# A state-space readout with its operands swapped, smaller readout tables, and its result turned on chip

## Chip, cores and metric

One Trainium2 chip, eight cores, one launch. The time is device microseconds of the slowest core. Each core computes 128 of the 1024 output tokens (OWN = 128); nothing is exchanged between cores, so each core also computes the state-space inputs of all 256 context and 1024 latent tokens.

## The reference, cut to what matters

```
h    = rmsnorm(x) * (1 + scale) + shift          # adaLN; the same for ctx
proj = h @ in_w                                  # -> u_pool | u_ssm | z
S5, 64 groups of 16 channels, 64 complex states, two directions:
  a_bar = exp(lam * dt);  b_bar = (a_bar - 1) / lam * b
  h_t = a_bar * h_{t-1} + b_bar @ u_t            # forward and backward scans
  y   = Re(C h)_fwd + Re(C h)_bwd
y    = gelu(y + d_skip * u_ssm)
y1, y2 = split(y @ glu_w + glu_b);  ssm_out = y1 * sigmoid(y2)
mix  = (concat(pool_out, ssm_out) * silu(z)) @ out_w
out  = rmsnorm(x + gate * mix) * final_g
```

All in fp32. pool_out is a multi-scale box-mean mixer.

## The kernel before, in words

Five engines run programs of their own, ordered by semaphores; each queue is in order.

**Ahead of the loop.** adaLN vectors (L525), the RMS norm, and the projection of all 1280 tokens on the state-space columns by split fp32 matmuls (L485 to L487). The projection goes to DRAM (u_scr) and comes back as X[(t h), group, chunk]: tokens are cut in chunks of L = 8, and a chunk's 8 tokens x 16 channels fill the 128 partitions. NC = 160 chunks make 10 slots of OC = 16; the last slot is the core's own.

**Quads and batches.** The 64 groups are done four at a time (GQ = 4, a quad q, 16 of them); four quads make a batch (QB = 4, four batches). Per quad:
- GpSimd builds ET (L1448 to L1461, six large operations at L1459 to L1461), the columns of powers of a_bar times b_bar, and BZ and DZ (L1467 to L1471).
- turn_e (TensorE, L638) transposes ET to PSUM, e_evict (ScalarE, L868) copies it to E. turn_e(q+1) waits for s_read(q): both use PSUM banks 0 to 3.
- states (TensorE, L647): each chunk's contribution to the state, real and imaginary, 160 columns.
- slots (VectorE, L1257 to L1277): multiplies these by WT (L1263, L1264), copies the own slot to Sown (L1269, which ends in s_read), reduces each slot (L1273) and stores Ls.
- readout_tables (VectorE, L1234 to L1252): F, the powers 0 to 8 (JP = 9) of a_bar times C, real and imaginary, two sign changes and six operations.
- strips (TensorE, L662, L666): F times BZ gives the taps of the direct part, for -7 to 7 steps; strip_evict (ScalarE, L862) copies them out, and lay_taps (SP, eight DMAs, L427) lays them as the Toeplitz matrix Mt.

After each fourth quad, scan (VectorE, L1279 to L1310) takes the ten slots and the own chunks to the states H at the own chunks' borders, with the rotations R that GpSimd makes in turns.

**Readout** (TensorE, L670 to L685). Per group three matmuls: Mt with the own X, and F real and imaginary with H. The 128-wide matrix is the stationary operand, 16 chunks are the moving columns, out is y[(t h), chunk] in PSUM bank 5. It waits for hs_ready, and sends quad_read, for which SP's lay_taps (Mt ring of 4), VectorE's tables (F ring of 7) and ScalarE's load_x (X ring of 7) wait. For batch b it runs in quads 4b+5 and 4b+6, one part of a quad's four groups at a time between fill units; the last batch runs in one piece behind four output units.

**gelu** (ScalarE, L871) evicts y and stores it in eight DMAs to y_scr (L879); at the end SP loads it as yT_in (L412) and ScalarE copies it into token order (L917), yT, for the GLU (L617).

**Fill units.** TensorE's time in the loop is filled with matmuls that need nothing of it: z (L579), pool (L589), pool_mix (L601), turns (L555), placed by a planner: FILL_BEFORE and STRIP_AT say how many stand ahead of turn_e(q+1) and behind strips(q). By it quads 5, 10 and 13 have one unit between states(q) and turn_e(q+1), and 6, 9 and 14 have none. Weights come by SP in units of 1 MB (L385, L389), a ring of three, in the end six; SP interleaves them with lay_taps, in order. The first unit of the end's further slots waits for s_done of the last quad. Behind the loop: output units (L627), the last readout, output units, GLU bias and units (L613, L617), output units, last norm.

## Time and profile before

| what | us |
|---|---|
| median of two runs (880.25 to 895.98) | 888.11 |
| the profiled execution's own time | 892.45 |
| its span on the slowest core, core 2 | 890.7 |
| spans of the eight cores | 824.8 to 890.7 |
| the loop over quads, from the projection's end to states(15) | about 413 to 739 |

Instructions carry the line of the kernel; PE is TensorE, PEld its weight load, DVE VectorE, ACT ScalarE, POOL GpSimd, SP the DMA issuer. An fp32 matmul shows as two records. The granted clock is a share of TensorE's full speed. The chain of waits names at each moment what the end depended on.

### The profile page before, as it was taken

Reading aid. Unit: us, or ns where it says so; the run is one execution under the profiler, and the core shown is the slowest. Engines: PE = TensorE matmul, PEld = TensorE weight load, DVE = VectorE, ACT = ScalarE, POOL = GpSimd, SP = SyncE. Lnnn points to the kernel's source line nnn. Section 1 sums busy time; section 2 is a strip of 40 time slices with the busy share of each in tenths; the row PEclk is TensorE's granted clock in tenths of the full one; section 3 lists DMA queues with packets and bytes.
Section 4 is the critical chain, followed back from the end, with each engine's and each line's share of the span. In section 5 each row is a group of like instructions: output and inputs, shape, how many; then the busy total and the mean of one; then the engine's idle time right before and its main releaser. Section 6 shows DMA issues by size and latency. Waiting matters only on the chain.

```text
span 890.7 us, 11005 instructions; the slowest of 8 cores (824.8 to 890.7 us)
## 1 busy us (share of the span) xinstructions
PE 728.1 (82%) x4240; PEld 501.8 (56%) x4240; DVE 560.9 (63%) x799; ACT 198.1 (22%) x359; POOL 298.7 (34%) x391
## 2 busy tenths in 40 slices
PE   1566878769799999995767569889986996999994
PEld 0012555448577778884544248647965984764441
DVE  5325576834678898995597986698849867000104
ACT  2603130323433343331111111212130121010011
POOL 1000000000233444466898948556754800000000
PEclk9976989997788888898787766676667666667898
DMA  8987859643777853174453424483457206956941
GB/s 252 333 276 240 246 176 284 216 131 77 201 226 219 257 150 97 36 236 109 101 188 107 157 69 133 117 221 105 126 141 193 77 19 172 267 178 182 341 157 47
DMA packets 108030, 152.72 MB, mean 171 GB/s; under 512 B 27717, under 2 KB 81989, under 8 KB 106057
## 3 DMA queue, kind: packets, MB, share of 16 engines
q1 hardware_dynamic: 86794, 136.82, 51.1%
q10 hardware_dynamic: 19456, 6.82, 3.6%
q0 software_dynamic: 1728, 8.39, 2.9%
q8 instruction: 33, 0.54, 0.3%
q14 instruction: 19, 0.16, 0.1%
HBM read 136.79 MB, written 11.01 MB: 166 GB/s over the span
## 4 chain that ended last, share of the span: by engine, by line
PE 53%; DVE 18%; DMA 14%; POOL 8%; SPq 3%; issue 2%; ACT 0%; DVEq 0%; POOLq 0%; ACTq 0%
DMA ada_buf<-in_ada_mod 8%; PE ps L485 6%; PE ps L486 6%; PE ps L487 6%; PE ps L627 4%; PE ps L617 4%; DMA y<-in_xT 3%; PE ps L579 3%; PE ps L647 3%; PE ps L683 3%; PE ps L682 3%; PE ps L589 3%; PE ps L681 2%; PE ps L510 2%; PE ps L638 2%
## 5 line engine op out<-in xcount | busy, mean ns | idle before, releaser
L485 PE MATMUL ps<-h_hi,w_hi 128*128 128x512 f32 (+1 forms) x384 | 151.2, 394 | 22.3 <-DVE h_lo L1103 19.8
L486 PE MATMUL ps<-h_lo,w_hi 128*128 128x512 f32 (+1 forms) x384 | 147.7, 385 | 0.0
L487 PE MATMUL ps<-h_hi,w_lo 128*128 128x512 f32 (+1 forms) x384 | 147.2, 383 | 0.0
L485 PEld LDWEIGHTS ps<-h_hi,w_hi 128*128 128x128 f32 x384 | 81.4, 212 | 48.3 <-issue 20.3
L487 PEld LDWEIGHTS ps<-h_hi,w_lo 128*128 128x128 f32 x384 | 81.5, 212 | 11.9
L486 PEld LDWEIGHTS ps<-h_lo,w_hi 128*128 128x128 f32 x384 | 81.6, 213 | 11.1
L638 PE MATMUL ps<-ident,ET 128*128 128x128 f32 x128 | 29.3, 406 | 67.1 <-DVEq L1271 41.6
L1103 DVE SCALAR_TENSOR_TENSOR h_lo<-y,mod,h_hi 128x1024 fp32r<-128x1024 f32 x48 | 73.9, 1539 | 0.0
L579 PE MATMUL ps<-w,h_own 128*128 128x512 f32 x128 | 69.8, 698 | 0.0
L868 ACT ACTIVATE E<-ps 128x256 f32<-128x256 f32 x64 | 19.4, 390 | 224.5 <-PE ps L638 217.3
L638 PEld LDWEIGHTS ps<-ident,ET 128*128 128x128 f32 x128 | 24.9, 221 | 72.5 <-issue 49.6
L1376 POOL DMA_DIRECT2D w_raw<-in_w_ssm x8 | 4.5, 558 | 171.0 <-PE ps L487 170.8
L525 PE MATMUL ps<-ada_buf,cs 128*2 128x256 f32 x512 | 42.2, 444 | 23.2 <-DMA ada_buf<-in_ada_mod 21.2
L627 PE MATMUL ps<-w,brT 128*128 128x512 f32 x96 | 53.2, 720 | 7.8 <-ACT brT L885 7.7
L1263 DVE TENSOR_TENSOR TV<-ps,WT 128x1280 f32<-128x1280 f32 x16 | 23.9, 1492 | 55.5 <-PE ps L647 54.9
L1336 DVE TENSOR_TENSOR sg<-ps,sg 128x512 f32<-128x512 f32 x2 | 1.4, 688 | 87.6 <-ACT sg L921 87.6
L772 ACT ACTIVATE h_hi<-y,mod 128x1024 fp32r<-128x1024 f32 x48 | 54.6, 1137 | 0.0
L647 PEld LDWEIGHTS ps<-X,E 128*128 128x128 f32 x256 | 44.8, 227 | 7.4 <-issue 7.0
L1273 DVE TENSOR_REDUCE sred<-TV 128x80 f32<-128x1280 f32 x32 | 46.1, 1481 | 2.3
L647 PE MATMUL ps<-X,E 128*128 128x160 f32 x256 | 46.1, 345 | 1.4 <-ACT E L868 1.4
L1461 POOL TENSOR_TENSOR ET<-TG 128x512 f32<-128x512 f32 x32 | 43.9, 1373 | 2.5
L1095 DVE TENSOR_TENSOR w_lo<-w_raw,w_hi 128x768 fp32r<-128x768 f32 x24 | 26.0, 1085 | 29.1 <-POOLq L1383 16.6
(239 smaller groups left out, 1318.8 us busy)
## 6 DMA issues: line engine op xcount, KB each, us to landing
ada_buf<-in_ada_mod SPq DMA_DIRECT2D x64, 512.0 KB, 7.0
gate_w<-in_ada_gate SPq DMA_DIRECT2D x32, 512.0 KB, 5.9
w<-in_w_z SPq DMA_DIRECT2D x32, 512.0 KB, 4.9
w<-in_out_w SPq DMA_DIRECT2D x32, 512.0 KB, 7.3
y<-in_xT SPq DMA_DIRECT2D x8, 1280.0 KB, 19.1
w<-in_w_pool SPq DMA_DIRECT2D x16, 512.0 KB, 5.0
w<-in_glu_w SPq DMA_DIRECT2D x16, 512.0 KB, 8.5
w_raw<-in_w_ssm SPq DMA_DIRECT2D x48, 128.0 KB, 4.0
```

The lines of the kernel that those rows point to most:

```text
L485: pe.matmul(dst, wh, ah, start=start, stop=False, skip_group_check=True)
L486: pe.matmul(dst, wh, al, start=False, stop=False, skip_group_check=True)
L487: return pe.matmul(dst, wl, ah, start=False, stop=stop, skip_group_check=True)
L525: mm = pe.matmul(ps[32 * q:32 * q + 2, 7, ADA], cs[:, k, :], ada_buf[n % 4][:, q, :], start=k == 0, stop=k == KT - 1)
L579: mm = pe.matmul(ps[:, 7, :], h_own[:, k, :], w[:, NB * kk:NB * (kk + 1)], start=k == 0, stop=k == KT - 1)
L627: mm = pe.matmul(ps[:, n, :], brT[:, i, :], w[:, NB * n:NB * (n + 1)], start=i == 0, stop=False)
L638: mm = pe.transpose(ps[:, g, 128 * ri:128 * (ri + 1)], ET[:, q % 2, ri, g, :, :].rearrange("p t h -> p (t h)"), ident[:, :])
L647: mm = pe.matmul(ps[:, g, NC * ri:NC * (ri + 1)], E[:, q % 2, g, ri, :], X[:, s, g, :], start=True, stop=True)
L772: act.activation(h_hi[s][:, TC:], y[:, k, TC:], ACT.Identity, bias=mod[:, 1, k, 0:1]).then_inc(sm("h_hi_ready"), 1)
L1103: STT(h_lo[s][:, TC:], y[:, k, TC:], mod[:, 1, k, 0:1], hi[:, TC:], ALU.add, ALU.subtract).then_inc(sm("h_ready"), 1)
L1273: e = dve.tensor_reduce(sred[:, i, :, :].rearrange("p g s -> p (g s)"), t.rearrange("p g s c -> p (g s) c"), AX.X, ALU.add)
L1461: link(TT(ET[:, s, ri, :, :, :], t0, t1, op))
```

## The change

1. F holds the powers 0 to 4 (JF = 5) rather than 0 to 8: six operations of 320 columns, no sign changes (the signs go into kap, e_evict and the operation). Powers 5 to 8 come from using states, and input matrices, that are already multiplied by the fourth power: scan makes Hm, the states and the states times the fourth power (six operations on 128 partitions in place of four on 64), and ScalarE lays them in H (lay_h); BZ gets two more blocks from ET; strips takes five pieces a group in place of three.
2. The readout is swapped: the states, or the own inputs padded with zeros (Xo, filled by ScalarE's keep_x, zeroed once), are stationary, 32 wide (two halves of the powers x 16 chunks), and 64 columns of Mt or F move. The four quads of a batch go to the PSUM partitions 0, 32, 64 and 96. Four terms, four groups, four quads: 64 matmuls. It runs in one piece, in quads 4b+5; the last batch behind three output units.
3. y does not go through DRAM: turn_y (TensorE, 16 matmuls with the identity, behind turn_e(q+1) of quads 4b+6, and behind the fourth output unit) turns it, y_out (ScalarE) writes yT.
4. The own slot stands at both ends of the PSUM row, so that the nine past slots are one block: slots and Ls have 9 slots rather than 10, and Sown is copied in four pieces rather than two.
5. The X ring goes from 7 to 3, with room for the own slot twice.

```diff
-JP = L + 1
+JF = L // 2 + 1
...
-XRING = 7
+XRING = 3
+KEEP = 8
...
-                        sp.wait_ge(sm("et_ready"), NQ)
+                        sp.wait_ge(sm("bz_ready"), NQ)
...
             def states(q):
                 s = q % XRING
-                pe.wait_ge(sm(f"x_quad{s}"), 16 * (q // XRING + 1))
+                pe.wait_ge(sm("x_kept"), q + 1)
                 pe.wait_ge(sm("e_evicted"), q + 1)
                 for g in range(GQ):
                     for ri in range(2):
-                        mm = pe.matmul(ps[:, g, NC * ri:NC * (ri + 1)], E[:, q % 2, g, ri, :], X[:, s, g, :], start=True, stop=True)
+
+                        mm = pe.matmul(ps[:, g, NC * ri:NC * (ri + 1)], E[:, q % 2, g, ri, :], X[:, s, g, OC * ri:OC * ri + NC], start=True, stop=True)
                 mm.then_inc(sm("s_done"), 1)
 
 
-            TAPS = ((0, 2, JP, SH), ((L - 1) * SH, 0, 1, 2 * SH), (L * SH, 1, L, 0))
+
+
+            TAPS = ((0, 2, JF, 4 * SH), (3 * SH, 1, JF, SH), (7 * SH, 0, 1, 2 * SH), (8 * SH, 1, JF, 0), (12 * SH, 1, JF - 1, 3 * SH))
 
             def strips(q):
                 pe.wait_ge(sm("f_ready"), q + 1)
@@ -667,48 +671,62 @@
                                    skip_group_check=True)
                 mm.then_inc(sm("strip_done"), 1)
 
-            def readout(b, first, last):
-                if first == 0:
-                    for s in range(2):
-                        pe.wait_ge(sm(f"m_loaded{s}"), 16 * L * QB // 2 * (b + 1))
-                    pe.wait_ge(sm("hs_ready"), b + 1)
-                    if b > 0:
-                        pe.wait_ge(sm("y_evicted"), b)
-                for i in range(GQ * first, GQ * last):
-                    q, g = QB * b + i // GQ, i % GQ
-                    s = q % FRING
-                    o = ps[:, 5, OC * i:OC * (i + 1)]
-                    pe.matmul(o, Mt[i // GQ][:, g, :], X[:, q % XRING, g, NC - OC:NC], start=True, stop=False, skip_group_check=True)
-                    pe.matmul(o, F[s][:, g, 0, SH:], H[:, i, 0, :], start=False, stop=False, skip_group_check=True)
-                    mm = pe.matmul(o, F[s][:, g, 1, SH:], H[:, i, 1, :], start=False, stop=True, skip_group_check=True)
-                    if g == GQ - 1:
-                        mm.then_inc(sm("quad_read"), 1)
...
+            def readout(b):
+                for x in range(2):
+                    pe.wait_ge(sm(f"m_loaded{x}"), 16 * L * QB // 2 * (b + 1))
+                pe.wait_ge(sm("hs_ready"), b + 1)
+                if b > 0:
+                    pe.wait_ge(sm("yT_ready"), b)
+
+
+                for g in range(GQ):
+                    for term in range(4):
+                        for n in range(QB):
+                            q = QB * b + n
+                            o = ps[32 * n:32 * (n + 1), 5, 64 * g:64 * (g + 1)]
+                            if term < 2:
+                                mm = pe.matmul(o, Xo[:, q % KEEP, g, OC * (1 - term):OC * (3 - term)], Mt[n][:, g, 64 * term:64 * (term + 1)],
+                                               start=term == 0, stop=False, skip_group_check=True)
+                            else:
+                                mm = pe.matmul(o, H[:, GQ * n + g, term - 2, :, :].rearrange("p a c -> p (a c)"), F[q % FRING][:, g, term - 2, SH:],
+                                               start=False, stop=term == 3, skip_group_check=True)
+                            if g == GQ - 1 and term == 3:
+                                mm.then_inc(sm("quad_read"), 1)
+
+            def turn_y(b):
+
+                pe.wait_ge(sm("y_evicted"), b + 1)
+                for t in range(L // 2):
+                    for n in range(QB):
+                        o = ps[64 * (n % 2):64 * (n % 2) + 64, 5, 128 * (n // 2):128 * (n // 2 + 1)].rearrange("p (a t c) -> p a t c", a=2, t=L // 2)
+                        mm = pe.matmul(o[:, :, t, :], yst[:, t, :, :].rearrange("p g h -> p (g h)"),
+                                       ident[:, 32 * n:32 * (n + 1)].rearrange("p (a c) -> p a c", a=2), start=True, stop=True, skip_group_check=True)
+                mm.then_inc(sm("y_turned"), 1)
 
             turn_e(0)
             for q in range(NQ):
 
                 states(q)
 
-                parts = {1: [0, 1], 2: [2, 3]}.get(q % QB, []) if q > QB else []
                 for u in range(FILL_BEFORE[q], STRIP_AT[q]):
                     unit(u)
-                    for part in parts[0:1]:
-                        readout(q // QB - 1, part, part + 1)
-                    parts = parts[1:]
-                for part in parts:
-                    readout(q // QB - 1, part, part + 1)
+                if q % QB == 1 and q > QB:
+                    readout(q // QB - 1)
                 if q + 1 < NQ:
                     turn_e(q + 1)
+                if q % QB == 2 and q > QB:
+                    turn_y(q // QB - 1)
                 strips(q)
                 for u in range(STRIP_AT[q], FILL_BEFORE[q + 1]):
                     unit(u)
 
-            for u in range(FILL, FILL + 4):
...
+            for u in range(FILL, FILL + 3):
                 unit(u)
-            readout(NBAT - 1, 0, QB)
+            readout(NBAT - 1)
+            unit(FILL + 3)
+            turn_y(NBAT - 1)
...
-                for g in range(GQ):
-                    e = act.activation(E[:, q % 2, g, :, :], ps[:, g, 0:256].rearrange("p (ri n) -> p ri n", ri=2), ACT.Copy)
+                for ri in range(2):
+                    e = act.activation(E[:, q % 2, :, ri, :], ps[:, 0:GQ, 128 * ri:128 * (ri + 1)], ACT.Copy, scale=1.0 - 2.0 * ri)
                 e.then_inc(sm("e_evicted"), 1)
+
+            def keep_x(q):
+                act.wait_ge(sm(f"x_quad{q % XRING}"), 16 * (q // XRING + 1))
+                if q >= KEEP:
+                    act.wait_ge(sm("quad_read"), q - KEEP + 1)
+                act.activation(X[:, q % XRING, :, 0:OC], X[:, q % XRING, :, NC:], ACT.Copy)
+                act.activation(Xo[:, q % KEEP, :, OC:2 * OC], X[:, q % XRING, :, NC:], ACT.Copy).then_inc(sm("x_kept"), 1)
 
             def gelu(b):
                 act.wait_ge(sm("quad_read"), QB * (b + 1))
                 if b > 0:
-                    act.wait_ge(sm("y_stored"), Y_DMAS * b)
-                act.activation(yst[:, :, :], ps[:, 5, 0:GB * OC].rearrange("p (g c) -> p g c", g=GB), ACT.Gelu_apprx_tanh).then_inc(sm("y_evicted"), 1)
-                act.wait_ge(sm("y_evicted"), b + 1)
-                y_rows = y_scr[GB * SH * b:GB * SH * (b + 1)].rearrange("(g h) t c -> t h g c", h=SH)
-                for t in range(L):
-                    act.dma_start(y_rows[t], yst[SH * t:SH * (t + 1), :, :]).then_inc(sm("y_stored"), 16)
+                    act.wait_ge(sm("y_turned"), b)
+                act.activation(yst[:, :, :, :], ps[:, 5, 0:256].rearrange("p (g t h) -> p t g h", g=GQ, t=L // 2), ACT.Gelu_apprx_tanh) \
+                    .then_inc(sm("y_evicted"), 1)
+
+            def lay_h(b):
+
+                act.wait_ge(sm("hm_ready"), b + 1)
+                if b > 0:
+                    act.wait_ge(sm("quad_read"), QB * b)
+                for x in range(2):
+                    act.activation(H[0:64, :, :, x, :], Hm[0:64, x, :, :, :], ACT.Copy)
+                    e = act.activation(H[64:128, :, :, 1 - x, :], Hm[64:128, x, :, :, ::-1], ACT.Copy)
+                e.then_inc(sm("hs_ready"), 1)
+
...
+            def y_out(b):
+                act.wait_ge(sm("y_turned"), b + 1)
+                act.activation(yT[:, 2 * b:2 * b + 2, :].rearrange("p k (c t) -> p k t c", t=L),
+                               ps[:, 5, 0:2 * OWN].rearrange("p (k t c) -> p k t c", k=2, t=L), ACT.Copy).then_inc(sm("yT_ready"), 1)
...
+            act.wait_ge(sm("own_zeroed"), 1)
+            keep_x(0)
             e_evict(0)
             for q in range(NQ):
                 units_out(FILL_BEFORE[q], STRIP_AT[q])
                 if q + 1 < NQ:
                     e_evict(q + 1)
+                    keep_x(q + 1)
+                if q % QB == 2 and q > QB:
+                    y_out(q // QB - 1)
                 strip_evict(q)
                 if q + 2 < NQ:
                     load_c(q + 2)
                     load_x(q + 2)
                 units_out(STRIP_AT[q], FILL_BEFORE[q + 1])
 
-                if q in (QB + 2, 2 * QB + 2, NQ - 1):
+                if q % QB == 0 and q > 0:
+                    lay_h(q // QB - 1)
+                if q % QB == 1 and q > QB:
                     gelu(q // QB - 1)
+            lay_h(NBAT - 1)
             gelu(NBAT - 1)
-
...
-                TS(cq[:, c, :, 1, :], cq[:, c, :, 1, :], -1.0, None, ALU.mult)
-                link(TS(cq[:, c, :, 2, :], cq[:, c, :, 0, :], -1.0, None, ALU.mult))
-                t0, t1 = (TV[:, i, 0:GQ * JP * SH].rearrange("p (g j h) -> p g j h", g=GQ, j=JP) for i in range(2))
+                t0, t1 = (TV[:, i, 0:GQ * JF * SH].rearrange("p (g j h) -> p g j h", g=GQ, j=JF) for i in range(2))
 
                 def cb(e):
-                    return cq[:, c, :, e:e + 1, :].broadcast_to([128, GQ, JP, SH])
+                    return cq[:, c, :, e:e + 1, :].broadcast_to([128, GQ, JF, SH])
 
                 def qb(ri):
-                    return pwq[:, :, ri, GQ * q:GQ * (q + 1)].rearrange("p j g -> p g j").unsqueeze(3).broadcast_to([128, GQ, JP, SH])
-                for ri, e0, e1 in ((0, 0, 1), (1, 1, 2)):
-                    TT(t0, cb(e0), qb(0), ALU.mult)
-                    link(TT(t1, cb(e1), qb(1), ALU.mult))
-                    link(TT(F[q % FRING][:, :, ri, :].rearrange("p g (j h) -> p g j h", j=JP), t0, t1, ALU.add))
+                    return pwq[:, :, ri, GQ * q:GQ * (q + 1)].rearrange("p j g -> p g j").unsqueeze(3).broadcast_to([128, GQ, JF, SH])
+
+                for ri, op in ((0, ALU.subtract), (1, ALU.add)):
+                    TT(t0, cb(0), qb(ri), ALU.mult)
+                    link(TT(t1, cb(1), qb(1 - ri), ALU.mult))
+                    link(TT(F[q % FRING][:, :, ri, :].rearrange("p g (j h) -> p g j h", j=JF), t0, t1, op))
...
-                src = ps[:, 0:GQ, 0:2 * NC].rearrange("p g (s c) -> p g s c", c=OC)
+                src = ps[:, 0:GQ, OC:2 * NC - OC].rearrange("p g (s c) -> p g s c", c=OC)
                 t0, t1 = (TV[:, i, :].rearrange("p (g s c) -> p g s c", g=GQ, c=OC) for i in range(2))
-                wr, wi = (WT[:, GQ * q:GQ * (q + 1), i, :].unsqueeze(2).broadcast_to([128, GQ, 2 * NSLOT, OC]) for i in range(2))
+                wr, wi = (WT[:, GQ * q:GQ * (q + 1), i, :].unsqueeze(2).broadcast_to([128, GQ, 2 * NPAST, OC]) for i in range(2))
                 TT(t0, src, wr, ALU.mult)
                 TT(t1, src, wi, ALU.mult)
 
                 g0 = GQ * (q % QB)
                 for rows, way in ((slice(0, 64), slice(None)), (slice(64, 128), slice(None, None, -1))):
-                    own = ps[rows, 0:GQ, 0:2 * NC].rearrange("p g (ri c) -> p g ri c", ri=2)[:, :, :, NC - OC:NC]
-                    e = dve.tensor_copy(Sown[rows, g0:g0 + GQ, :, :], own[:, :, :, way])
+                    for ri in range(2):
+                        own = ps[rows, 0:GQ, (2 * NC - OC) * ri:(2 * NC - OC) * ri + OC]
+                        e = dve.tensor_copy(Sown[rows, g0:g0 + GQ, ri, :], own[:, :, way])
...
+                    dve.wait_ge(sm("hs_ready"), b)
+
+                TT(Hm[:, 0, :, 0, :], u0[:, :, 0, :], u1[:, :, 1, :], ALU.add)
+                link(TT(Hm[:, 0, :, 1, :], u1[:, :, 0, :], u0[:, :, 1, :], ALU.subtract))
+                p4 = [pw[:, 4, ri, gs].unsqueeze(2).unsqueeze(3).broadcast_to([128, GB, 2, OC]) for ri in range(2)]
+                TT(u0, Hm[:, 0, :, :, :], p4[0], ALU.mult)
+                link(TT(u1, Hm[:, 0, :, :, :], p4[1], ALU.mult))
+                TT(Hm[:, 1, :, 0, :], u0[:, :, 0, :], u1[:, :, 1, :], ALU.add)
+                link(TT(Hm[:, 1, :, 1, :], u0[:, :, 1, :], u1[:, :, 0, :], ALU.subtract))
+                dve.sem_inc(sm("hm_ready"), 1)
...
+                for rows, c0, t in ((slice(0, 64), 3 * SH, 3), (slice(64, 128), 4 * SH, 4)):
+                    e = gp.tensor_copy(BZ[rows, s, :, :, c0:c0 + SH], ET[rows, s, :, :, t, :].rearrange("p ri g h -> p g ri h"))
+                link(e)
```

## Rows read from the trace of the kernel before

**Rows 1.** The cores: us from first to last instruction, mean granted clock.
```profile
...
core 2: 890.7 us, clock 0.782
```

**Rows 2.** The page: busy time by engine, and the chain that ended last.
```profile
...
PE 728.1 (82%) x4240; PEld 501.8 (56%) x4240; DVE 560.9 (63%) x799; ACT 198.1 (22%) x359; POOL 298.7 (34%) x391
...
PE 53%; DVE 18%; DMA 14%; POOL 8%; SPq 3%; issue 2%; ACT 0%; DVEq 0%; POOLq 0%; ACTq 0%
```

**Rows 3.** Stretches: us, then busy PE, PEld, DVE, ACT, POOL, granted clock, DMA.
```profile
...
413.00:473.00 60.00, 31.90 (x216) 21.74 (x216) 49.00 (x52) 11.07 (x30) 54.39 (x79) 0.73 0.49 133
520.00:573.00 53.00, 52.96 (x368) 40.50 (x368) 35.37 (x44) 10.24 (x27) 34.63 (x63) 0.68 0.39 107
573.00:603.00 30.00, 20.24 (x105) 11.20 (x104) 28.82 (x39) 2.50 (x8) 17.24 (x19) 0.71 0.85 229
768.00:787.00 19.00, 19.00 (x98) 19.00 (x97) 0.00 (x0) 0.07 (x1) 0.00 (x0) 0.54 0.81 272
```

**Rows 4.** Waits, 410 to 740 us: total us, times, longest.
```profile
...
POOL DZ L1467 <- PE ps L666: 66.8, 9, 13.0
```

**Rows 5.** Stretches of the seven readout parts: the first, the last, their sum.
```profile
...
535.43:543.71 8.28, 8.28 (x49) 8.28 (x49) 8.18 (x8) 0.00 (x0) 7.89 (x10) 0.61 0.12 26
...
767.57:786.89 19.32, 19.32 (x98) 19.02 (x98) 0.00 (x0) 0.00 (x0) 0.00 (x0) 0.55 0.81 271
sum 68.19, PE 68.19 PEld 67.89 DVE 47.58 ACT 1.09 POOL 30.32; mean PE 9.74 PEld 9.70 DVE 6.80 ACT 0.16 POOL 4.33
```

**Rows 6.** Chain, last readout: start, us, two of its pairs.
```profile
...
768.74 0.27 PE ps L681 x2
...
785.61 0.43 PE ps L681 x2
```

**Rows 7.** Order of time, TensorE, two turns with strips: start, us.
```profile
...
438.75 1.04 PE L638 MATMUL ps<-ident,ET 128*128 128x128 f32 x8
439.72 1.06 PE L662 MATMUL ps<-F,BZ 128*16 128x112 f32 x48
...
520.04 1.94 PE L638 MATMUL ps<-ident,ET 128*128 128x128 f32 x8 [18.19 <-DVEq L1271]
521.90 1.80 PE L662 MATMUL ps<-F,BZ 128*16 128x112 f32 x48
523.64 0.25 PE L666 MATMUL ps<-DZ,ident 16*16 16x16 f32 x8
```

**Rows 8.** Order of time: turn_e behind its wait; a ScalarE eviction.
```profile
...
576.77 1.94 PE L638 MATMUL ps<-ident,ET 128*128 128x128 f32 x8 [3.63 <-DVEq L1271]
...
501.88 0.60 ACT L854 ACTIVATE zs<-ps 128x512 f32<-128x512 f32 x1 [9.73 <-PE ps L579]
```

**Rows 9.** Order of time, boundary: VectorE, then GpSimd.
```profile
...
589.79 1.48 DVE L1310 TENSOR_TENSOR H<-TV 64x256 f32<-64x256 f32 x1
...
593.98 0.96 DVE L1240 TENSOR_SCALAR cq<-cq 128x64 f32<-128x64 f32 x1 [0.22 <-DVE H L1310]
...
595.07 0.76 DVE L1250 TENSOR_TENSOR TV<-cq,pwq 128x576 f32<-128x576 f32 x1
...
599.69 1.49 DVE L1263 TENSOR_TENSOR TV<-ps,WT 128x1280 f32<-128x1280 f32 x1
...
589.66 1.32 POOL L1461 TENSOR_TENSOR ET<-TG 128x512 f32<-128x512 f32 x1
...
593.55 1.33 POOL L1461 TENSOR_TENSOR ET<-TG 128x512 f32<-128x512 f32 x1
```

**Rows 10.** VectorE alone, the last scan's H, in order of time.
```profile
...
753.84 0.42 DVE L1309 TENSOR_TENSOR H<-TV 64x256 f32<-64x256 f32 x1
```

**Rows 11.** Chain, the end: load behind taps, output units, yT.
```profile
...
757.54 5.98 DMA w<-in_out_w
...
786.89 14.29 PE ps L627 x24
801.18 0.28 issue
```

102 lines of the change are left out of this document (48 added, 54 removed).

## Prediction, made before the changed kernel was run

> **What bounds the kernel now.** I read in this order. First the spans of all cores [rows 1]: core 2 sets the time, at a granted clock of 0.782. Then the page [rows 2]: TensorE is busy 82% of the span, and it holds 53% of the chain that ended last, VectorE 18%. An average hides the stages, so third the table by stretches [rows 3]. Up to about 413 us there is adaLN and the projection, which the change leaves alone. From 413 to 739 us run the sixteen quads of the state-space stage, then the end with the last readout, GLU and output projection. In 520 to 573 and 768 to 787 TensorE never rests. In 573 to 603 VectorE is busy 28.8 of 30 us and TensorE 20: the boundary between two batches, where slots(7), scan(1), readout_tables(8) and slots(8) follow each other while turn_e(9) waits for PSUM. So a batch has a TensorE part (some 53 us) and a VectorE part (some 30 us). GpSimd has room behind the first 60 us: nine of its waits for strips add up to 66.8 us [rows 4].
>
> Fourth, what the readouts cost [rows 5]. Seven stretches of matmuls from Mt and F (two parts for each of three batches, one undivided at the end) hold TensorE without a gap for 68.19 us; the last takes 19.32. [...]
>
> **The swapped readout.** Before: 48 matmuls a batch, 96 records, 128-wide weights, 16 columns. After: 64 matmuls, 128 records, the states or inputs as 32-wide weights, 64 columns of table moving, four quads side by side in four column groups. The trace has no such row. The nearest is the strip matmul, also 128 rows deep and in four column groups, 16-wide: 48 records in 1.80 us (0.0375 each) at the lower level and 1.06 us (0.022) at the upper [rows 7]. From below: 128 x 0.022 = 2.8 us. From above, if the groups did not overlap: a quarter of a 0.213 us record for the weights, 0.053, and for 64 moving columns half of what a turn of 128 takes at the lower level (1.94/8 = 0.24 [rows 7]), 0.12, together 0.17, so 22 us. I take 0.039 a record, nearest to the strips' lower level: 5.0 us a batch.
>
> [...]
>
> **Turning y on chip.** turn_y adds 16 matmuls (32 records) a batch, weights 64 wide. From below 32 x 0.022 = 0.7 us, from above 32 x 0.213 = 6.8 us (a 128-wide record [rows 6]). Taken: 0.07 a record, 2.2 us, nearer the strips because the weights are half as wide and only 32 columns move. It replaces 32 stores, one load and one copy, which lay beside output units: TensorE waited 0.28 us for yT [rows 11]. I count nothing for them. The last gelu has an output unit as cover, and y_out three more, which took 14.29 us [rows 11]; without these the GLU would wait for both.
>
> **Strips.** 24 matmuls become 40 (48 records, 80), narrower ones. The short DZ matmuls pass at 0.25/8 = 0.031 [rows 7]: 80 x 0.03 = 2.4 against 1.8, +0.6 us a quad; bounds 0 (80 x 0.022) and +1.2 (80 x 0.0375). Three of four quads in a batch lie on TensorE's path; the fourth is beside the VectorE part.
>
> **A new stall.** Before, readout parts stood in quads 5, 6, 9, 10, 13, 14 between states(q) and turn_e(q+1). turn_e waits for s_read(q), and slots takes 3.6 us for it: at 576.77, where nothing stands between, TensorE idles 3.63 us [rows 8]. Now the whole readout stands in 5, 9, 13. Quad 10 still has a pool unit ahead, 6 and 14 have nothing: +3.6 us each. (0 if the PSUM reads came at once; 6.5 if slots first had to wait out a table build of 2.9.)
>
> **VectorE's part.** Slots: 9 past slots for 10, so TV and sred by a tenth (about -0.15 for each of four), Sown in four copies for two (+0.2): -0.4, and 0 for its part up to s_read. Tables: 6 operations of 576 elements at 0.76 become 6 of 320; from 1.49 at 1280 and 0.76 at 576 [rows 9] an element costs 1.04 ns, so 0.49 each, -1.6 us, and the two sign changes (L1240 and L1241) go. Scan: four H operations on 64 partitions become six on 128. Alone one takes 0.42 [rows 10], in the boundary up to 1.48 [rows 9], each as long as the GpSimd operation beside it: VectorE and GpSimd take turns, and size hardly counts. The last of GpSimd's six ET operations starts at 593.55 and ends at 594.9; so the sixth H operation takes the place of L1240 in that row, ending near 595.3 (595.05 before). Net: -1.6 for tables, -0.4 slots, +0.2: -1.8 us a boundary. Bounds: -3.5 (all uncovered) and +2.6 (two more contended operations, tables contended too).
>
> **The rest.** lay_h on ScalarE: four copies of 512 elements, 0.60 each [rows 8], 2.4 us, queued behind strip_evict and, in quad 8, z_out: there TensorE reaches the readout 2.6 us after z is ready, so about +0.7 us once; elsewhere a fill unit covers it, and in the end 14 us of output units. Behind it in the queue stands gelu, which nobody needs soon. keep_x is two small copies ahead of strip_evict; the X ring of 3 still loads two quads ahead. GpSimd gets two more copies of about 0.4 a quad, covered by its waits [rows 4]; in the stretch from 413 us, where GpSimd is busy 54 of 60 us [rows 3], +2 is met by shorter contention with the tables: 0 (bounds -3, +3). On SP the tap DMAs wait for quad_read, which now comes at the end of a readout, 2 us later; strips(q+2) are 20 us away. The chain at 738 to 763 us (unit_load and three lay_taps, then a load of 5.98 us from 757.54 [rows 11]) stays: the last readout begins behind it, at about 763.5. After that a unit of 1.05 MB takes 3.9 us at the 272 GB/s of 768 to 787 [rows 3], and TensorE 4.8 us (14.29 for three), so weights don't become the wait.
>
> **The sum**, against this execution. Up to 520 us: a boundary -1.8, strips +0.6: -1.2. 520.04 to 603.28: readouts -15.95 + 5.0, turn_y +2.2, strips +1.8, stall +3.6, boundary -1.8: -5.2. To 687.67: -16.57 + 5.0 + 2.2 + 1.8 + 0.7 - 1.8: -8.7. To 738.65: -16.35 + 5.0 + 2.2 + 1.8 + 3.6: -3.8. The end: -19.32 + 5.0 + 2.2: -12.1. Together -31 us. The profiled execution took 892.45 us (span 890.7), so 861.5; it stands 4.3 us above the median shown, 888.11, which gives **857 us**.
>
> **Rivals.**
> Better: the readout passes at 0.025 (3.2 us), turn_y in 1.0, and the clock, no longer pulled down twice a batch, spares turn_e and strips half their lower-level price (1.94 and 1.80 against 1.04 and 1.06 [rows 7]), some 1.5 us a batch. 4 x (1.8 + 1.2) + 3 x 1.5 = 16: 841 us. For it: the upper level is held through units. Against: turn_e after a wait starts at the lower level. Chance 0.20.
> The VectorE part takes the gain: in the boundaries the six H operations and the six table operations all meet GpSimd, each lasting about 1.25 instead of 0.42 or 0.49. Then a boundary grows by 2.6 rather than shrinking by 1.8, and slots(6) and (14) start late by 2: 3 x 4.4 + 4 = 17: 874 us. For it: 1.48 in company against 0.42 alone. Against: near 595 us GpSimd stops and the tables run at 0.76 [rows 9]. Chance 0.17.
> Slower: the column groups don't overlap in the readout, 0.17 us a record, 22 us each: 4 x 17 = 68 more, 925 us. Zero is reached at 0.039 + 31/512 = 0.10 us a record. Against it the strips' 0.0375. Chance 0.05. A milder form of it, in which the swap saves TensorE nothing (the old 17 us a batch, 0.13 a record), would give 4 x 12 = 48 more, 905 us.
>
> **Chances.** Forecast 0.58, its own range 848 to 867; rivals as given. 2% is about what a measurement of this kernel can tell: the borders are 870.3 and 905.9. Faster: 0.58, 0.20 and a quarter of the 0.17: 0.82. Same 0.13, slower 0.05. The range takes in the better rival and the VectorE one: 836 to 877.
>
> **What would show it.** Readouts of 128 records in 4 to 6 us; turn_y 2 us behind turn_e of quads 6, 10, 14; a wait of TensorE of about 3.6 us on VectorE ahead of turn_e(7) and turn_e(15); boundary waits shorter by under 2 us; the last readout starting about 25 us after states(15) as before, and GLU 12 us sooner behind it. Wrong: readout records above 0.06 us, readout_tables operations above 1 us in the boundaries, or TensorE waiting for x_kept, hs_ready or GpSimd's bz.

## The result, and the profile after

In the first comparison the changed kernel took 830.9 us in the median, the kernel before 893.7: ratio 0.925 [0.919, 0.931], 62.8 us saved. The forecast was 857 against 888, 31 us, range 836 to 877. The time lies outside the range, on the fast side. In three later comparisons, on three chips, the same two kernels gave 0.961, 0.964 and 0.961, 30 to 35 us. So there are two questions: what the change itself gives, and why it looked twice as large the first time. Single executions, of either kernel, are some per cent longer when the cores of a die show a lower granted clock (e15, below: 888 and 892 us with one die at 0.76 to 0.79, 843 to 851 without); the later ratios come from executions without this, while most of the first comparison's had it.

The profiled execution of the changed kernel took 821.93 us, its slowest core 820.1. The cores, with their mean granted clock (before: [rows 1]):

```profile
core 3: 820.1 us, clock 0.851
...
core 7: 801.3 us, clock 0.888
```

The page (before: [rows 2]):

```profile
PE 629.2 (77%) x5008; PEld 424.1 (52%) x5008; DVE 542.1 (66%) x809; ACT 210.8 (26%) x378; POOL 302.5 (37%) x423
...
PE 43%; DVE 26%; DMA 15%; POOL 9%; issue 3%; SPq 2%; ACT 1%; DVEq 0%; POOLq 0%; ACTq 0%
```

TensorE runs 768 more records in 99 us less (part of it is the higher clock), and 10 points of the chain have left it. VectorE has taken 8 of them.

Order of time, TensorE, core 3, quads 5 and 6 (start, us): the forecast's steps in one place (before: [rows 5, 7, 8]).

```profile
529.70 0.43 PE L688 MATMUL ps<-Mt,Xo 128*32 128x64 f32 x16
529.95 0.41 PE L691 MATMUL ps<-F,H 128*32 128x64 f32 x16
...
531.29 0.41 PE L691 MATMUL ps<-F,H 128*32 128x64 f32 x16
531.63 1.09 PE L639 MATMUL ps<-ident,ET 128*128 128x128 f32 x8
532.65 1.08 PE L666 MATMUL ps<-F,BZ 128*16 128x48 f32 x80
...
544.88 1.88 PE L639 MATMUL ps<-ident,ET 128*128 128x128 f32 x8 [5.19 <-DVEq L1318]
546.70 1.87 PE L702 MATMUL ps<-ident,yst 128*64 128x32 f32 x32
```

From 529.70 to about 531.7 the whole readout of a batch passes: 128 records, 16 every 0.22 us, 0.0155 us each. The forecast said 5.0 us; it is 2.0. turn_y takes 1.87 (2.2 forecast). Eighty strip records take 1.08, as long as 48 did at the upper level [rows 7]: +0, not +0.6. Then turn_e(7) waits 5.19 us for VectorE where 3.6 was forecast.

The waits of TensorE for VectorE (total us, times, longest): the kernel before, core 2, 510 to 739 us; the changed one, 510 to 701 us; then the boundary into the third batch in both, in order of time.

```profile
PE ps L638 <- DVEq L1271: 35.9, 4, 18.2
```
```profile
PE ps L639 <- DVEq L1318: 67.4, 9, 19.4
```
```profile
603.28 1.94 PE L638 MATMUL ps<-ident,ET 128*128 128x128 f32 x8 [6.42 <-DVEq L1271]
```
```profile
587.88 1.94 PE L639 MATMUL ps<-ident,ET 128*128 128x128 f32 x8 [12.58 <-DVEq L1318]
```

TensorE has less to do, and waits longer for VectorE. Not all of this growth is the change's: where the kernel before ran at the higher clock (e10, below), TensorE was sooner done there too and waited 10.4 to 11.8 us at this boundary (cores 0, 2 and 3), against 12.4 and 13.1 in the changed kernel (e5 core 2, e11 core 0). Over 410 to 740 us, core 0, kernel before (e10) and changed kernel (e11) on one chip:

```profile
PE ps L638 <- DVEq L1271: 50.2, 6, 17.3
```
```profile
PE ps L639 <- DVEq L1318: 66.3, 9, 18.6
```

Over all eight cores these are 50.2 to 57.1 and 62.7 to 68.9 us: VectorE was the next in line.

The GLU in the end, as stretches inside it: core 2 and core 5 of the kernel before, core 3 of the changed one. Columns as in [rows 3]; the last but two is the granted clock.

```profile
820.00:848.00 28.00, 28.00 (x61) 12.35 (x61) 2.68 (x4) 1.46 (x3) 0.00 (x0) 0.81 0.99 336
```
```profile
770.00:798.00 28.00, 27.85 (x74) 12.20 (x73) 2.67 (x4) 4.31 (x8) 0.00 (x0) 1.00 0.94 328
```
```profile
746.00:774.00 28.00, 28.00 (x62) 12.18 (x61) 0.00 (x0) 0.00 (x0) 0.00 (x0) 0.94 1.00 328
```

Nothing was changed in this stage. Core 2 runs it at 0.81 of full speed and needs 35.7 us for its 64 records; core 5 at 1.00 and core 3 of the changed kernel at 0.94 need 29.4. 0.81 is neither of the two levels that the prediction reckoned with, and the core that it read had it. Those two are the lower and the upper of [rows 7]: core 2 shows 0.50 in 521.9 to 523.6, where the strips take 1.80 us, and 1.00 in 439.7 to 440.7, where they take 1.06.

Summed over the clock records of each trace, the level of 0.81 lasted: in this execution of the kernel before 404 and 411 us on cores 2 and 3, 269 to 273 on cores 0, 1, 6 and 7, none on cores 4 and 5; in the changed kernel's 156 to 160 us on cores 0 to 3, all of it ahead of 396 us, none on the others. In the changed kernel's a whole die had it, in the kernel before's not: cores 5 and 6 lie on one die (cores 4 to 7), and show there, columns as above,

```profile
654.00:666.00 12.00, 12.00 (x85) 11.51 (x83) 10.28 (x13) 1.09 (x2) 10.91 (x28) 0.95 0.29 79
```
```profile
654.00:666.00 12.00, 12.00 (x53) 10.60 (x52) 11.78 (x15) 0.24 (x1) 10.91 (x13) 0.81 0.60 148
```

with TensorE busy throughout in both. Here the cores had the level in pairs.

### The profile page after: what moved, and what is told of

Read it like the earlier page. It is cut to its first block, busy times and chain, and to the rows that moved or that the text cites. A ratio compares the mean times of both kernels' runs of the same rounds, so it can differ in the third digit from the quotient of the medians.

```text
span 820.1 us, 12584 instructions; the slowest of 8 cores (801.3 to 820.1 us)
## 1 busy us (share of the span) xinstructions
PE 629.2 (77%) x5008; PEld 424.1 (52%) x5008; DVE 542.1 (66%) x809; ACT 210.8 (26%) x378; POOL 302.5 (37%) x423
## 4 chain that ended last, share of the span: by engine, by line
PE 43%; DVE 26%; DMA 15%; POOL 9%; issue 3%; SPq 2%; ACT 1%; DVEq 0%; POOLq 0%; ACTq 0%
DMA ada_buf<-in_ada_mod 9%; PE ps L486 7%; PE ps L487 6%; PE ps L488 6%; PE ps L628 4%; DMA y<-in_xT 4%; PE ps L618 4%; PE ps L526 2%; PE ps L511 2%; PE ps L580 2%; DVE TV L1309 2%; DVE sred L1320 2%; PE ps L649 2%; DVE TV L1310 2%; DVE h_lo L1148 2%
## 5 line engine op out<-in xcount | busy, mean ns | idle before, releaser
L639 PE MATMUL ps<-ident,ET 128*128 128x128 f32 x128 | 25.0, 360 | 95.3 <-DVEq L1318 67.4
L639 PEld LDWEIGHTS ps<-ident,ET 128*128 128x128 f32 x128 | 20.1, 186 | 101.7 <-issue 71.6
L887 ACT ACTIVATE E<-ps 128x512 f32<-128x512 f32 x32 | 17.4, 594 | 184.2 <-PE ps L639 184.2
L580 PE MATMUL ps<-w,h_own 128*128 128x512 f32 x128 | 60.2, 615 | 0.0
L790 ACT ACTIVATE h_hi<-y,mod 128x1024 fp32r<-128x1024 f32 x48 | 54.6, 1138 | 0.0
L628 PE MATMUL ps<-w,brT 128*128 128x512 f32 x96 | 45.0, 624 | 8.4 <-ACT brT L923 7.5
L1309 DVE TENSOR_TENSOR TV<-ps,WT 128x1152 f32<-128x1152 f32 x16 | 21.7, 1358 | 38.3 <-PE ps L649 37.4
L789 ACT ACTIVATE h_hi<-y,mod 128x256 fp32r<-128x256 f32 x48 | 24.3, 505 | 83.7 <-PE ps L488 43.5
L1512 POOL TENSOR_TENSOR ET<-TG 128x512 f32<-128x512 f32 x32 | 43.1, 1347 | 2.5
L1320 DVE TENSOR_REDUCE sred<-TV 128x72 f32<-128x1152 f32 x32 | 41.8, 1348 | 2.3
L649 PEld LDWEIGHTS ps<-X,E 128*128 128x128 f32 x256 | 37.8, 196 | 6.2 <-issue 5.9
L472 PE MATMUL ps<-sq,ones 128*32 128x320 f32 x128 | 19.5, 741 | 27.8 <-ACT sq L764 27.8
## 6 DMA issues: line engine op xcount, KB each, us to landing
w<-in_out_w SPq DMA_DIRECT2D x32, 512.0 KB, 14.3
w_raw<-in_w_ssm SPq DMA_DIRECT2D x48, 128.0 KB, 4.5
```

The lines of the kernel that those rows point to most:

```text
L580: mm = pe.matmul(ps[:, 7, :], h_own[:, k, :], w[:, NB * kk:NB * (kk + 1)], start=k == 0, stop=k == KT - 1)
L628: mm = pe.matmul(ps[:, n, :], brT[:, i, :], w[:, NB * n:NB * (n + 1)], start=i == 0, stop=False)
L639: mm = pe.transpose(ps[:, g, 128 * ri:128 * (ri + 1)], ET[:, q % 2, ri, g, :, :].rearrange("p t h -> p (t h)"), ident[:, :])
L649: mm = pe.matmul(ps[:, g, NC * ri:NC * (ri + 1)], E[:, q % 2, g, ri, :], X[:, s, g, OC * ri:OC * ri + NC], start=True, stop=True)
L790: act.activation(h_hi[s][:, TC:], y[:, k, TC:], ACT.Identity, bias=mod[:, 1, k, 0:1]).then_inc(sm("h_hi_ready"), 1)
L1320: e = dve.tensor_reduce(sred[:, i, :, :].rearrange("p g s -> p (g s)"), t.rearrange("p g s c -> p (g s) c"), AX.X, ALU.add)
```

## By stage, over all cores

Three stretches of TensorE's work in the profiled executions, worked out for each core from the starts and ends of its groups: turn_e(0) to turn_e(5) (A), turn_e(5) to the end of states(15) (B), from there to TensorE's last matmul (C). Medians of eight cores, us:

| kernel, comparison | A | B | C | C up to the GLU |
|---|---|---|---|---|
| before, first | 92.6 | 217.6 | 141.0 | 67.8 |
| before, e1 / e10 / e15 | 91.8 / 91.9 / 91.6 | 193.0 / 192.8 / 193.1 | 133.8 / 126.0 / 129.3 | 63.6 / 62.1 / 64.7 |
| changed, first | 89.4 | 184.6 | 110.0 | 45.3 |
| changed, e5 / e11 / e14 | 88.9 / 88.9 / 89.9 | 184.3 / 183.7 / 184.8 | 109.7 / 109.8 / 109.9 | 44.5 / 45.2 / 45.4 |

The changed kernel's profiled execution is the same everywhere. That of the kernel before lost 24.6 us in B and 7 to 15 in C in the first comparison alone. The exceptions there are the two cores without the 0.81: core 5 (B 193.2, C 123.6, mean clock 0.876) already ran as all cores do later, and core 4 (B 193.2, C 136.5) did in B.

## The experiments

All ratios are to the kernel before on the same chip in the same comparison. e1 to e4 ran together, e5 to e8, e9 to e12, and e13 to e15.

### The controls

> The kernel before, unchanged, for the granted clock of its cores over several executions. Theory A (work only): the level that TensorE is granted in the busy stretches (0.81 or 1.0) is not set by the kernel; then the eight cores here show mean clocks spread like those of the changed kernel (0.77 to 0.89, many at 0.88), corrected for the lower level inside the readouts, and some executions have all cores near 830 us. Theory B (clock): the old readouts, 68 us of 128-wide weight loads, also pull down what is granted in the stretches between them; then most cores of every execution sit at 0.78 to 0.81 and 875 to 890 us, and hardly one execution is under 860 us. Time 893 us either way, within 1%.

854.9 us, 0.998 [0.996, 1.001]; 39 us below the first comparison's 893.7 with nothing changed. Mean clock, median of cores, 0.849. The expected 893 is missed, and so are both theories' clocks: the cores lie close together (0.83 to 0.87), neither spread from 0.77 to 0.89 nor at 0.78 to 0.81.

> The changed kernel, unchanged, beside the kernel before in one session, with the granted clock of each core. The first comparison gave 0.925; in the session of the first four runs the kernel before took 855.9 us and not 893.7, at core clocks of 0.84 to 0.86 instead of 0.78 to 0.88. If the size of the gain hangs on what TensorE is granted, then with the kernel before near 855 the ratio is 0.965 to 0.975 (about 829 us), and the forecast step by step (31 us) is near; with the kernel before near 890 it is 0.92 to 0.93 again. If the gain is the change's own work alone, it is 0.925 in both.

818.4 against 853.1: 0.961 [0.957, 0.965], -34.7 us; a little more than the 0.965 to 0.975 expected.

> The kernel before, unchanged, as one of the compared kernels: 1.00. Its mean granted clock for each core is what is wanted: theory (the extra 28 us of the first comparison were the grant of 0.81 to the kernel before) wants the changed kernel's ratio, measured on the same chip, to follow this clock: about 0.96 where the cores of this one show 0.84 to 0.87, 0.92 to 0.93 where they show under 0.81.

> The changed kernel again. Theory (the gain by itself is some 30 to 35 us, the rest of the first comparison was the granted clock): ratio 0.955 to 0.966 if the kernel before runs at mean clocks of 0.84 to 0.87 on this chip, 0.92 to 0.93 if it runs under 0.81. Rival (the first comparison was the rule and the second the exception): 0.92 to 0.93 whatever the clock.

e10: 1.002 [0.998, 1.006]. e11: 819.5 against 849.5, 0.964 [0.957, 0.970], -30.0 us, with the kernel before at 0.869 and the changed one at 0.884. The rival (0.925 whatever the clock) falls.

> The changed kernel, unchanged: the ratio follows the clock of the kernel before: 0.955 to 0.967 where that shows mean clocks of 0.84 to 0.87, 0.92 to 0.935 where under 0.81.

> The kernel before, unchanged, for its clock by core: 1.00; about 850 to 856 us where its cores show 0.84 to 0.87, 885 or more where they show under 0.81.

e14: 0.961 [0.955, 0.967], -33.5 us; e15: 1.000 [0.998, 1.003] at 847.6 us and 0.869. So one comparison out of four gave more, and it is the one in which most cores of the kernel before showed a mean of 0.78 to 0.81. The ratio follows that clock.

The lower clock belongs to neither kernel alone, nor to one chip. Beside e15, on that chip, two executions of the kernel before had one die at 0.76 to 0.79 and took 887.6 and 892.3 us, where the others took 843 to 851. In the first comparison the changed kernel had cores at or under 0.84 in 11 of its 14 listed executions; one with a die at 0.77 to 0.79 took 848.1. So with both kernels held back as far as this, the gap is some 40 to 44 us (an estimate from these three executions, on different chips), with neither held back 30 to 35. The 62.8 us of the first comparison is neither: its kernel before never came under 868, while the changed one reached 822 and had its median at 830.9. Why nearly all executions were affected there stays open.

### The swap alone

```diff
-    o = ps[:, 5, OC * i:OC * (i + 1)]
-    pe.matmul(o, Mt[i // GQ][:, g, :], X[:, q % XRING, g, NC - OC:NC], ...)
+    o = ps[32 * n:32 * (n + 1), 5, 128 * g:128 * (g + 1)]
+    mm = pe.matmul(o, X[:, q % XRING, g, NC - 2 * OC:NC], Mt[n][:, g, :], ...)
```

> The kernel before with one part of the change: the readout's operands swapped, in one piece in quads 5, 9, 13 and behind four output units (32-wide states or inputs stationary, 128 columns of Mt or F moving, 48 matmuls a batch in four column groups), all else as before: tables of nine powers, ten slots, y through DRAM. The y that it stores is not the reference's (wrong channels and chunks are taken), so its time is that of the order and the shapes. Readout by the changed kernel's trace (128 records of 64 columns in 2.0 us): 96 records of 128 columns, 2.5 to 3.5 us. Theory A: saves 4 x 16 = 64 us of TensorE less two stalls of 3.6 and less what VectorE then bounds, so 835 to 850 us, most of the change. Rival (the tables and slots carry a large part, since VectorE is on the path once the readout is short): 860 to 875 us.

848.9 us, 0.994 [0.991, 0.996], 7 us. It lies in theory A's 835 to 850 only because the kernel before took 855.9 there; the saving is a sixth or less of what A meant. The readout fell to 2.8 us (96 records), and hardly anything of it arrives: B 190.3 (from 193.0), C 131.8 (from 133.8). In the loop VectorE takes it: turn_e's waits for VectorE, 410 to 740 us, core 2 of e1 and of e2:

```profile
PE ps L638 <- DVEq L1271: 55.0, 6, 20.6
```
```profile
PE ps L638 <- DVEq L1269: 81.4, 10, 20.7
```

The three readouts of the loop are 26.5 us shorter (35.0 and 8.5), and the wait is 26.4 us longer. The chain of the end, core 2:

```profile
736.66 0.39 ACT yst L873
...
742.04 2.63 ACTq L877
744.70 8.33 DMA y_scr<-yst
753.04 6.86 DMA yT_in<-y_scr
759.92 2.04 ACT yT L915
761.96 0.20 issue
762.16 7.16 PE ps L613 x8
```

The readout ends at 736.6, and y then takes 25 us to the DRAM and back; in the kernel before it took at most the 14.6 us from [rows 11]. The eight stores need 7.6 us to be issued (737.07 to 744.67), and the last one 8.33 to land. TensorE stands idle for 13.9 us and starts the GLU at the lower level (0.50; L613 7.16 us, where it is 3.70 at 1.00 in the changed kernel). A shorter readout by itself is swallowed, by VectorE in the loop and by the round trip in the end. That the weight loads, which used to run under the long readout, now stand in y's way is argued, not shown.

### y by DRAM in the changed kernel

```diff
-            turn_y(NBAT - 1)
...
+                for t in range(L):
+                    act.dma_start(y_rows[t], yst[SH * t:SH * (t + 1)]...).then_inc(sm("y_stored"), 16)
...
+                    sp.wait_ge(sm("y_stored"), Y_DMAS * NBAT)
+                    sp.dma_start(yT_in[:, :, :], y_scr....)
```

> The changed kernel with one part undone: y goes through DRAM as before (gelu, eight stores a batch, one load, one copy into yT), turn_y and y_out left out. The y that it stores is in the swapped layout, so the GLU's input is not the reference's; sizes and counts of the transfers are those of before. My prediction counted the round trip as nothing, for then output units would hide it. By e2_swap_only, where TensorE waited 13.9 us for yT, the last batch's stores queue behind weight loads: + 12 to + 18 us in the end, -1 us a batch in the loop (turn_y gone), so +10 to +16. If it is hidden: -4 to 0.

839.9 us, 0.984 [0.977, 0.990]: 21.5 us more than e5, above the 10 to 16 expected. B falls to 181.8 (no turn_y, -2.5), C rises to 128.3 (+18.6), all of it before the GLU (63.8 against 44.5), where TensorE now stands idle for 15.1 to 18.5 us. So the turn on chip, which the prediction counted at nothing in the end, is worth as much there as the readout (putting the old shape back adds 18.2, e12), and e2 shows that the readout alone gives 2: each needs the other.

### The price of the readout itself

```diff
+                for i in range(3 * GB):
+                    pe.matmul(ps[:, 5, 256 + OC * (i % GB):...], Mt[i % QB][:, i // QB % GQ, :],
+                              Xo[:, (QB * b + i % QB) % KEEP, i // QB % GQ, OC:2 * OC], ...)
```
(e3, e12: 48 matmuls of the old shape into an unused part of the bank.)
```diff
-                for g in range(GQ):
+                for rep, g in [(r, g) for r in range(2) for g in range(GQ)]:
```
(e4: each swapped readout twice.)

> The changed kernel with 48 matmuls of the old readout's shape (128-wide weights from Mt, 16 moving columns, results unused) ahead of each of the four readouts. Their own length is 13 us (0.27 a pair) to 20 us (0.43) a batch. Theory A (work only): in the three batches a part is hidden where TensorE waited for VectorE (3 to 5 us each), so + 4 x 16 - 12 = +45 to +60 us, and the pace of the 512-column matmuls elsewhere (0.43 us a record) stays. Theory B (clock): more than the added length, the GLU's records go from 0.43 to 0.52 us on most cores and the time comes near the kernel before, +65 us or more.

> The changed kernel with each swapped readout done twice (the second pass repeats the first, same result). By the trace it adds 128 records, 2.0 us, a batch: in the end the whole 2.0, in quad 5 hidden if VectorE's slots are later than TensorE. So +2 to +8 us, 0.2 to 1%. My prediction had 5.0 us for a readout; by that it would add 15 to 20 us, 2%.

> The changed kernel with the 48 old-shape readout matmuls added to each readout, again. The first time it took 1.0269 at a mean clock of 0.839 where the doubled short readout had 0.860. If long readouts lower the granted clock, this kernel's mean clock is again 0.02 or more below that of the changed kernel on the same chip, and its GLU records are spaced wider than the changed kernel's; if the clock is the chip's alone, both kernels show the same within 0.01.

e3: 879.3, 1.027 [1.024, 1.030]. e12: 874.1, 1.029 [1.024, 1.034], 54.6 us more than e11, within the 45 to 60 of theory A; B 222.7 (+39.0), C 128.0 (+18.2). e4: 834.0, 0.975 [0.971, 0.979]; against the changed kernel's 0.961 to 0.964 this is 9 to 12 us (an estimate, as no changed kernel ran beside it), above the 2 to 8 expected, mostly for a reason given below, and under the 15 to 20 of the prediction's price. Its first and third readouts mostly take 3.8 us, and B is 184.8, as in the changed kernel, so in the loop the second pass cost nothing that shows. C was 123.2, 13 more than the changed kernel's elsewhere. Most of that is in two places. The last readout takes 8.0 to 10.3 us on the eight cores instead of 2.0, for TensorE pauses in it, on core 0 so:

```profile
728.88 0.65 PE L691 MATMUL ps<-F,H 128*32 128x64 f32 x16 [4.66 <-issue]
```

What it paused for, the profile doesn't show. And the GLU records took 31.3 to 33.4 us on cores 0, 3 and 7 instead of 29.4: on this chip every core of e1 to e4, with old readouts or new, had 73 to 146 us at 0.81 (e4: 88 to 145). One readout of e12, order of time, core 0:

```profile
518.75 1.45 PE L580 MATMUL ps<-w,h_own 128*128 128x512 f32 x3
520.04 15.73 PE L681 MATMUL ps<-Xo,Mt 128*128 128x16 f32 x96
535.70 0.66 PE L691 MATMUL ps<-Mt,Xo 128*32 128x64 f32 x16
536.13 0.65 PE L694 MATMUL ps<-F,H 128*32 128x64 f32 x16
...
539.13 1.09 PE L639 MATMUL ps<-ident,ET 128*128 128x128 f32 x8
```

The old shape takes 0.164 us a record, ten times the new one. And the swapped records behind it come every 0.43 us for 16 instead of 0.22: TensorE had no idle time before them, yet the old shape has left the clock at its lower level; the stretch 520.0 to 539.2 has 0.64 with TensorE busy all of it. The kernel's mean clock is 0.863 where the changed kernel's on the same chip is 0.884, 0.021 lower: the old readouts do lower it. The second half of the expectation failed: the 64 GLU records of e12 take 27.7 to 29.7 us (cores 0, 3, 7), those of e11 27.7 to 29.8. The old readouts cost clock where they stand and just behind. They are not what brings the 0.81: in their profiled executions e12, e10 and e15, which all have them, show no time at that level on any core, and e4, with short readouts, shows as much as e1 with the old ones.

### What bounds the loop now: the tables

```diff
-                for ri, op in ((0, ALU.subtract), (1, ALU.add)):
+                for ri, op in ((0, ALU.subtract), (1, ALU.add)) if q < FRING else ():
```
(e7: VectorE's six table operations left out, from quad 7 on.)
```diff
-                for ri, x, z, op in ((0, br, bi, ALU.add), (1, bi, br, ALU.subtract)):
+                for ri, x, z, op in ((0, br, bi, ALU.add), (1, bi, br, ALU.subtract)) if q < QB else ():
```
(e9: GpSimd's six ET operations left out, from quad 4 on.)

> The changed kernel without the six table operations of readout_tables from quad 7 on (F keeps what quads 0 to 6 left; y is not the reference's). It tells how much of the loop VectorE still sets. Table time there is 2.9 us a quad alone and up to 8.3 us in GpSimd's company, 9 quads. If VectorE sets the loop (as waits of turn_e for s_read, 67 us in the changed kernel, say): two boundaries and most quads get shorter, -25 to -40 us. If TensorE does, as my prediction had it outside the boundaries: two boundaries of 3 to 4 us, -6 to -8 us.

> The changed kernel with GpSimd's six operations of the ET tables (L1510 to L1512, two of each) left out from quad 4 on; the rest of the tables and everything else stays, so the turns and readouts use stale factors there. Theory (VectorE's own table operations are slowed to 1.2 to 1.7 us each by GpSimd's working beside them, and the turns wait for VectorE): VectorE's table operations fall towards 0.5 us and the time falls by 8 to 16 us against the changed kernel, half to all of what leaving out VectorE's tables from quad 7 gave (0.9607 to 0.9415 there). Rival (GpSimd's tables lie beside other work, the wait is VectorE's own amount of work): under 4 us.

e7: 802.3, 0.942 [0.938, 0.945], 16.1 us less than e5, B 169.1; between the two expectations. e9: 783.2, 0.921 [0.916, 0.926], 36.3 us less than e11, A 79.6 and B 156.3 (-9.3, -27.4). The theory said 8 to 16, its rival under 4; both were too low. What went is the wait for VectorE. The waits of turn_e in the changed kernel (e11, core 0) and in e9 (core 7), 410 to 740 us:

```profile
PE ps L639 <- DVEq L1318: 66.3, 9, 18.6
PE ps L639 <- POOLq L1513: 26.7, 4, 12.7
```
```profile
PE ps L639 <- DVEq L1318: 29.9, 7, 9.1
PE ps L639 <- POOLq L1513: 27.4, 4, 12.7
```

The wait for GpSimd itself, which is for the ET of the first quads, is as long as before. VectorE's groups from 516 to 660 us, changed kernel (core 3), then e9 (core 7): count, busy us, mean ns.

```profile
L1296 DVE TENSOR_TENSOR TV<-cq,pwq 128x320 f32<-128x320 f32 x16 | 16.0, 1003 | 0.9 <-DVE Hm L1362 0.4
L1297 DVE TENSOR_TENSOR TV<-cq,pwq 128x320 f32<-128x320 f32 x16 | 13.5, 845 | 0.0
L1298 DVE TENSOR_TENSOR F<-TV 128x320 f32<-128x320 f32 x16 | 13.2, 826 | 0.6
...
L1336 DVE TENSOR_TENSOR TV<-Ls,W 128x144 f32<-128x144 f32 x8 | 6.9, 920 | 0.1
```
```profile
L1320 DVE TENSOR_REDUCE sred<-TV 128x72 f32<-128x1152 f32 x20 | 26.1, 1348 | 1.5
L1309 DVE TENSOR_TENSOR TV<-ps,WT 128x1152 f32<-128x1152 f32 x9 | 12.2, 1357 | 25.5 <-PE ps L649 25.2
...
L1297 DVE TENSOR_TENSOR TV<-cq,pwq 128x320 f32<-128x320 f32 x20 | 10.3, 513 | 0.0
L1298 DVE TENSOR_TENSOR F<-TV 128x320 f32<-128x320 f32 x20 | 10.1, 506 | 0.7
L1296 DVE TENSOR_TENSOR TV<-cq,pwq 128x320 f32<-128x320 f32 x20 | 9.9, 495 | 1.0 <-DVE Hm L1362 0.4
```

VectorE's tables fall to 0.5 us, the price that the prediction had for them, once GpSimd is quiet. L1309, which reads PSUM, and the reduction L1320 take 1.36 and 1.35 us in both kernels. So it isn't GpSimd's company as such. Held up are operations whose inputs all lie in SBUF, each until it lasts about as long as one of GpSimd's ET operations (L1510 to L1512: 1.19, 1.28 and 1.37 us in the mean): of the 32 of L1296 in 410 to 740 us, the 17 that ran for the most part beside one took 1.38 us in the mean, the other 15 took 0.53. In order of time, changed kernel, core 3:

```profile
608.97 1.28 DVE L1296 TENSOR_TENSOR TV<-cq,pwq 128x320 f32<-128x320 f32 x1
609.86 1.35 POOL L1511 TENSOR_TENSOR TG<-bq,pwe 128x512 f32<-128x512 f32 x1
610.16 1.39 DVE L1297 TENSOR_TENSOR TV<-cq,pwq 128x320 f32<-128x320 f32 x1
611.28 1.39 POOL L1512 TENSOR_TENSOR ET<-TG 128x512 f32<-128x512 f32 x1
611.59 1.44 DVE L1298 TENSOR_TENSOR F<-TV 128x320 f32<-128x320 f32 x1
```

A second input isn't needed for it: the sign change L1240 of the kernel before (core 2) has one, 128x64, and takes 0.96 to 1.31 us in the five of its sixteen times in which an ET operation (L1461) was running as it began, 0.20 to 0.68 in the others. An input from PSUM and the reduction are free of it: in the changed kernel (core 3) the sixteen of L1309 all take 1.36 us and the 32 of L1320 take 1.34 to 1.35, those beside an ET operation too.

It was so before the change. The same three operations in the kernel before, with 576 columns, core 2, 516 to 660 us:

```profile
L1252 DVE TENSOR_TENSOR F<-TV 128x576 f32<-128x576 f32 x15 | 13.3, 884 | 0.5
L1251 DVE TENSOR_TENSOR TV<-cq,pwq 128x576 f32<-128x576 f32 x14 | 12.8, 914 | 0.0
L1250 DVE TENSOR_TENSOR TV<-cq,pwq 128x576 f32<-128x576 f32 x14 | 12.3, 879 | 0.5
```

The three means add up to 2.68 us before and 2.67 after: with 44% of the columns gone, the tables of the loop take as long as they did (e10 core 0 and e11 core 0: 2.92 and 2.66).

### Two versions with the same result that are faster

```diff
-                while ahead < FILL_BEFORE[q + 1] + RING3:
+                while ahead < min(FILL_BEFORE[q + 1] + RING3, FILL if q < NQ - 1 else len(UNITS)):
```
(e8: the last taps ahead of the end's first weights on SP.)

> The changed kernel with one order changed: SP lays the taps of quads 13 and 14 before it asks for the first weights of the end's further slots, which wait for the last states. In the changed kernel lay_taps(13) starts only behind s_done(16), so strip_evict(15) and with it brT come 7.5 us late and the fourth output unit's weights later still (0.9 us wait, and the load of 13.3 us in the chain). Same result. If this chain sets the end: -6 to -10 us, faster than both kernels. If the bandwidth of the weights sets it (324 to 344 GB/s from 730 us on), the gain is given back there: -0 to -3 us.

815.5, 0.956 [0.951, 0.961]: 2.9 us less than e5, C 107.7 instead of 109.7: what was expected if the bandwidth of the weights sets the end. The intervals of e5 and e8 overlap.

```diff
-                link(gp.tensor_copy(BZ[:, s, :, :, 2 * SH:3 * SH], bq[:, s, :, :, :]))
...
+            def bz_lay(q):
+                act.wait_ge(sm("et_ready"), q + 1)
...
+                act.activation(BZ[:, s, :, :, 2 * SH:3 * SH], bq[:, s, :, :, :], ACT.Copy)
```
(e13: e8, and the five BZ copies of a quad on ScalarE, which was busy 26% of the span.)

> The changed kernel with the last two weights behind the taps (as in e8_taps_first) and the five BZ copies of a quad (L1520 to L1525 on GpSimd, about 2.2 us a quad) done by ScalarE behind keep_x; the same result. If GpSimd's own queue is the bound of the loop (its period of about 13 us), or if its copies too slow VectorE, the time falls by 5 to 20 us against e8's 0.956. If only the six ET products matter, through VectorE, it stays within 3 us of it: 0.952 to 0.960. It could rise by a few us where ScalarE's copies delay strip_evict or load_b comes too late.

806.6, 0.952 [0.946, 0.958]; 6.8 us less than e14, part of it e8's 2.9; the two intervals overlap a little. A and B have medians of 84.6 and 176.8, 5 and 8 us less, but B runs from 170.5 to 184.9, and the slowest core sets the time. By the time alone it is at the edge of the narrow theory (0.952 to 0.960); by the stages GpSimd's queue counts too: on the slowest core turn_e waits 9.0 us for GpSimd instead of 27, and 67.6 for VectorE as before. GpSimd in its turn now waits 39.0 us, in ten waits, for the load of bq, which the edit asks for a quad later. This kernel is the fastest here with the same result. A third ring slot for ET, or ET's products moved into the time in which VectorE reads PSUM, is what the rows ask for and wasn't tried.

## Why the prediction was wrong

Against the comparisons with like clocks (e10, e11 and e15, e14) the change gives A -3.0 / -1.7, B -9.1 / -8.3, C -16.2 / -19.4. The prediction had -1.2 for A, -17.7 for B (three batches), -12.1 for C: 31 in all, 30 to 35 measured. That sum is near by luck: its errors cancel.

- **The step that failed: "The sum, against this execution".** Every duration came from a core at 0.78 whose busy stretches were granted 0.81 or less, and the changed kernel was taken at the same grant. It wasn't: its profiled execution shows 0.851 to 0.888 and no 0.81 behind 396 us, and B of the kernel before was 217.6 where it is 193 elsewhere. With C's 7 to 15 us that is what lies between the forecast gain of 31 and the first comparison's 62.8. The sign stood in the view of [rows 1], on its other lines: in the same execution core 5 was 66 us faster, at 0.876.
- **The old readouts, 15.95, 16.57 and 16.35 us in the loop:** 34.5 to 37.3 us for all three in e10, not 48.9; a part of 48 records took 5.4 to 7.4 there, where the core that was read had 7.8 to 8.6.
- **The readout, 5.0 us:** 2.0 (3.8 to 4.3 in one of four on five of the cores, with a pause inside). The column groups overlap: by the 29.4 us of the GLU's 64 records of 512 columns, 64 columns by themselves would take 0.057 us a record (an estimate), and they come every 0.014 to 0.0155. The upper bound of 22, for groups that don't, is far off, and so is the slower rival. This term gains 3 us more each time than forecast, which about makes up for the cheaper old ones.
- **"I count nothing" for the round trip of y:** worth 18.6 us in the end, once the readout is short (e6). C gave 16 to 19 us and not 12, as the last readout and turn_y were 3 and 1.1 us cheaper than forecast, and the kernel before had waited up to 4.0 us for y (e10, core 6). The 0.28 us wait of [rows 11] showed a transfer that just fitted under 14.3 us of output units in that arrangement; with the readout cut and nothing else changed (e2) it lasted 25 us and 13.9 of them lay bare.
- **VectorE's part, -1.8 a boundary:** at like clocks the wait there grew by some 2 us (10.4 to 11.8 in e10, 12.4 and 13.1 in e5 and e11). The saving of 1.6 us on six tables was worked out from 0.76 and 0.49 us an operation, as if alone; in the mean of the loop they took 0.88 to 0.91 before and 0.83 to 1.00 after, as they met GpSimd's ET operations in both. In the boundary itself five of six did run at 0.48 to 0.49, and one at 1.25; there the six H operations were the dearer part, 0.43 to 1.74 each, 7.5 us. This is the second rival's mechanism (VectorE takes the gain), at some 9 us in B, less than its 17, and it came with the other gains. Core 0 of e10 spends 37.3 us on the readout parts in B, the changed kernel 6.0 and 5.6 on turn_y: 26 us less work, of which 9 arrived; the rest turned into waiting for VectorE (50.2 to 66.3).
- **The stall of 3.6 us** in quads 6 and 14: 5.19 and 7.74. **turn_y** 2.2: 1.87. **Strips** +0.6: 0. **Weights don't become the wait:** they do for 0.91 us, ahead of an output unit at 734.90.
- **The better rival (841)** had cheaper readouts and a higher clock and named both, but gave the clock 1.5 us a batch. Its gain of 47 us is farther from the 30 to 35 at like clocks than the forecast's 31.

Open: why the first comparison, and the chip of e1 to e4 in part, ran at 0.81 so much of the time, with old and with new readouts, and the others seldom. Old readouts lower the mean clock by 0.02 (e12).

## What to carry to other kernels

Read the granted clock of every core before pricing anything, and make the sum at both levels: a gain looked twice as large where the kernel before was held back more than the changed one. When work shrinks on the bounding engine, list what it covered (here a round trip to DRAM and a second engine's queue) and price each as if bare. Where VectorE's operations run beside GpSimd's, count those that read SBUF alone, not their elements: here 576 and 320 columns cost the same there (2.68 and 2.67 us for three).

## What the runs showed of the hardware

- Four column groups with 32-wide weights, all 128 rows deep, pass fp32 matmuls of 64 columns at 0.0155 us a record (0.031 a matmul) in the changed kernel, at the upper level (1.00), and at 0.027 in e12, near the lower (0.53); 128-wide weights for 16 columns take 0.164 in e12, with both levels in the stretch.
- TensorE busy without a gap on 128-wide weights and 16 columns fell to the lower level (e12, core 0: 1.00 from 520 to 524 us, 0.50 from 528 to 535.7; 0.64 in the mean over the 19.2 us).
- A third granted level, 0.81: in one execution of the kernel before the same 64 records took 32.9 to 35.7 us on six cores that had it, 29.4 and 30.5 on the two that had not. In e1 to e4, where all cores had it for part of the time, they took 29.3 to 33.4; in e5 to e15, where none had it, 27.7 to 30.8. In that one execution the cores had it in pairs, not by die: 269 and 273 us on cores 0 and 1, 404 and 411 on 2 and 3, none on 4 and 5, 273 and 272 on 6 and 7.
- A VectorE operation of 320 elements with both inputs in SBUF, 0.50 us in e9 without GpSimd's ET operations, takes up to 1.6 beside them in the changed kernel (L1296); one of 64 elements with one input takes 0.20 at its shortest and up to 1.31 (L1240, kernel before); one of 1152 elements with an input from PSUM takes 1.36 in both (L1309), a reduction of 1152 takes 1.35 (L1320). Six table operations a quad cost the same beside GpSimd with 576 columns and with 320 (2.68 and 2.67 us for three).
